# Expert loop of a mixture-of-experts block: up product of block g+2 ahead of the down product of block g

**Profiler page.** How to read it: one execution, slowest core, us unless ns; L and a number is a source line. 1 busy time by engine, 2 the same in 40 slices (tenths; PEclk the granted TensorE clock), 3 DMA queues, 4 the chain that set the end, 5 groups by cost and what they waited for, 6 DMA issues and landing times.

```text
span 1445.4 us, 36666 instructions
## 1 busy us (share of the span) xinstructions
PE 1309.0 (91%) x13312; PEld 631.0 (44%) x13313; DVE 662.1 (46%) x2249; ACT 286.8 (20%) x571; POOL 288.3 (20%) x456
## 2 busy tenths in 40 slices
PE   4999998889558998899999999998899899999992
PEld 3656665544323443344444444443344344444441
DVE  2014334633544555355555555554355455555555
ACT  3002224411111111111111111221121111111111
POOL 5400000000012222122222222222122222222221
PEclk9999999799679999899999999999999999999997
DMA  8520003336467999999999998999999999999994
GB/s 315 152 51 1 1 0 115 124 116 262 167 248 292 416 420 416 421 416 417 416 416 419 417 418 315 378 410 417 421 416 417 422 417 418 418 417 416 416 416 172
DMA packets 59808, 459.65 MB, mean 318 GB/s; under 512 B 8420, under 2 KB 8804, under 8 KB 27012
## 3 DMA queue, kind: packets, MB, share of 16 engines
q1 hardware_dynamic: 51220, 436.63, 73.1%
q0 software_dynamic: 8176, 22.36, 5.9%
q10 hardware_dynamic: 384, 0.26, 0.1%
HBM read 440.72 MB, written 18.51 MB: 318 GB/s over the span
## 4 chain that ended last, share of the span: by engine, by line
PE 83%; DMA 9%; DVE 4%; issue 2%; ACT 1%; POOL 0%; SPq 0%; DVEq 0%; POOLq 0%; ACTq 0%
PE PS L1489 36%; PE PS L1516 18%; DMA sb_arena<-in_w 7%; PE PS L1196 4%; PE PS L1202 4%; PE PS L1386 4%; PE PS L1526 2%; PE PS L1199 2%; PE PS L1200 2%; PE PS L1464 1%; PE PS L1369 1%; PE PS L1532 1%; PE PS L1496 1%; PE PS L1298 1%; PE PS L1247 1%
## 5 line engine op out<-in xcount | busy, mean ns | idle before, releaser
L1489 PE MATMUL PS<-sb_arena,sb_work 128*32 128x512 f32 x5184 | 585.2, 602 | 36.4 <-DMA sb_arena<-in_w 29.8
L1489 PEld LDWEIGHTS PS<-sb_arena,sb_work 128*32 128x32 f32 x5184 | 174.0, 111 | 397.9 <-issue 347.0
L1516 PE MATMUL PS<-sb_arena,sb_work 128*32 128x256 f32 x5184 | 296.5, 380 | 4.6
L1099 DVE TENSOR_SCALAR sb_work<-PS 128x256 f32<-128x256 f32 x81 | 34.4, 425 | 398.0 <-PE PS L1496 398.0
L1516 PEld LDWEIGHTS PS<-sb_arena,sb_work 128*32 128x32 f32 x5184 | 166.2, 110 | 111.1 <-issue 19.4
L755 ACT ACTIVATE sb_work<-PS 128x256 f32<-128x256 f32 x81 | 31.1, 384 | 811.0 <-PE PS L1526 811.0
L1112 DVE TENSOR_SCALAR sb_work<-PS,sb_gates 32x256 f32<-32x256 f32 x324 | 155.0, 478 | 10.0 <-PE PS L1516 0.7
L522 POOL TENSOR_TENSOR sb_sm<-sb_sm 128x1 f32<-128x1 f32 x85 | 16.9, 199 | 691.5 <-DVE sb_gidx L1090 691.5
L1067 DVE TENSOR_SCALAR sb_slots<-sb_ca,sb_b,sb_rk 128x128 bf16<-128x128 f32 x344 | 97.2, 373 | 64.6 <-issue 64.6
L531 POOL DMA_INDIRECT accd<-sb_work,sb_sidc x81 | 111.1, 1371 | 12.5 <-issue 0.9
L753 ACT ACT_TABLE_LOAD x81 | 103.9, 1283 | 1.4
(11 more groups left out here) (242 smaller groups left out, 1153.8 us busy)
## 6 DMA issues: line engine op xcount, KB each, us to landing
sb_arena<-in_w SPq DMA_DIRECT2D x192, 2048.0 KB, 20.0
sb_arena<-in_w_in SPq DMA_DIRECT2D x6, 2048.0 KB, 21.5
sb_arena<-in_x SPq DMA_DIRECT2D x8, 512.0 KB, 7.0
sb_arena<-in_w_out SPq DMA_DIRECT2D x2, 2048.0 KB, 11.5
accd<-sb_arena SPq DMA_DIRECT2D x4, 512.0 KB, 6.8
xfd<-sb_arena SPq DMA_DIRECT2D x4, 512.0 KB, 5.0
sb_arena<-accd SPq DMA_DIRECT2D x4, 512.0 KB, 5.2
out<-sb_arena SPq DMA_DIRECT2D x4, 512.0 KB, 2.7
```

The lines of the kernel that those rows point to most:

```text
L1489: last = mm(PS[group(c), b, :].rearrange("p (a n) -> p a n", a=2), xT[:, k % 2, group(k // 2)], w[:, k, :, c, :], start=k == 0, stop=False)
L1516: last = mm(PS[group(n), 4, 0:QD], actT[:, k % 2, group(k // 2)], w[:, k, n * QD:(n + 1) * QD], start=False, stop=k == KT - 1)
```

**Timings so far.**

| | us |
|---|---|
| median of 3 runs (lowest, highest) | 1449.11 (1448.54, 1452.64) |
| the profiled execution: its own time | 1447.24 |
| the profiled execution: span of its profile | 1445.4 |
| TensorE busy (share of the span) | 1309.0 (91%) |
| VectorE busy | 662.1 (46%) |
| ScalarE busy | 286.8 (20%) |
| GpSimd busy | 288.3 (20%) |
| up product (L1489), busy | 585.2 |
| up product, idle before it for weights by DMA | 29.8 |
| down product (L1516), busy | 296.5 |
| down product, idle before it | 4.6 |
| w1 and w2 chunks, 2048 KB each, median from issue to landing | 20.0 |
| SyncE's queue waiting for down products (L460) | 400.8 |
| SyncE's queue waiting for up products (L455) | 288.8 |

**Reference program.**

```python
def clamped_swiglu(hu):
    gate, lin = hu[..., :D_FF], hu[..., D_FF:]
    gate = jnp.minimum(gate, 7.0)
    lin = jnp.clip(lin, -7.0, 7.0)
    return gate * jax.nn.sigmoid(1.702 * gate) * (lin + 1.0)

def moe(h, ...):                     # tokens sorted by expert, padded to blocks
    ...
    def expert_block(args):
        tok, e = args
        xb = xf[tok]
        act = clamped_swiglu(xb @ w1[e] + b1[e])     # w1[e]: 1024 x 2048
        return act @ w2[e] + b2[e]                   # w2[e]: 1024 x 1024
    ...                              # rows times gate, summed into their tokens
```

**Change tried.** On TensorE the loop of block g turns its hidden rows, then runs the up product of g+2, then turns the gathered rows of g+3, runs the list product of g+5, and last the bias and down product of g. The gathers, the lists of rows and the copies of turned rows run one block further ahead to fit. The one-hot selector of the expert's bias is split in two, one for the up product and one for the down product, with a semaphore each. The order of the weight loads on SyncE and the two places for weights stay as they are.

```diff
@@ gpsimd
-            for n in (2, 3, 4):
+            for n in (2, 3, 4, 5):
                 pool.wait_ge(xT_done, n - 1)
                 gather(n, n % 2)
...
-                        pool.wait_ge(xT_done, g + 3)
-                        gather(g + 4, 1 - b)
+                        pool.wait_ge(xT_done, g + 4)
+                        gather(g + 5, b)
@@ scalar
-                        xT_copy(g + 2, b)
+                        xT_copy(g + 3)
@@ vector
                             hidden(g + 1, 1 - b)
                         dve.nop()
-                        slot_rows(g + 4, b, i + 2)
-                        slot_list(g + 5)
+                        up_selector(g + 3, 1 - b)
+                        slot_rows(g + 5, 1 - b, i + (2 + b))
+                        slot_list(g + 6)
                         outputs(g, b)
-                        selector(g + 2, b)
+                        down_selector(g + 1, 1 - b)
@@ tensor
-            def finish_block(g, at_place, par, b, i):
+            def turn_hidden(g, b):
 
                 pe.wait_ge(act_ready, g + 1)
                 for j in range(2):
                     last = nc.tensor.transpose(PS[:, 6, j * P:(j + 1) * P], pairs(gat[b], j), ident)
                 last.then_inc(actT_done, 1)
-                turn_x(g + 2, b, i + 1)
-                slot_product(g + 4)
-                pe.wait_ge(sel_ready, g + 2)
+
+            def output_bias(g, b):
+
+                pe.wait_ge(seld_ready, g + 1)
                 for n in range(Q):
-                    mm(PS[group(n), 4, 0:QD], selb[:, b, :], ball[:, 2 * D + n * QD:2 * D + (n + 1) * QD],
+                    mm(PS[group(n), 4, 0:QD], seld[:, b, :], ball[:, 2 * D + n * QD:2 * D + (n + 1) * QD],
                        start=True, stop=False)
                 pe.wait_ge(actT_ready, g + 1)
-                down(g, at_place, par)
...
             up(0, 0, 0, 0)
+            slot_product(2)
             turn_x(1, 1, 0)
+            up_of(1, places_of(1)[0], 1)
             slot_product(3)
-            up_of(1, places_of(1)[0], 1)
+            turn_x(2, 0, 1)
+            slot_product(4)
             with pe.Fori(0, (MAXBLK + 1) // 2) as i:
                 for b in range(2):
                     g = 2 * i + b
                     with pe.If(g < nb):
                         here, following = places_of(g)
-                        with pe.If(here % 2 == 0):
-                            finish_block(g, here, 0, b, i)
-                        with pe.Else():
-                            finish_block(g, here, 1, b, i)
-                        pe.nop()
+                        turn_hidden(g, b)
                         with pe.If(g + 2 < nb):
                             up_of(g + 2, following, b)
+                        pe.nop()
+                        turn_x(g + 3, 1 - b, i + (1 + b))
+                        slot_product(g + 5)
+                        output_bias(g, b)
+                        with pe.If(here % 2 == 0):
+                            down(g, here, 0)
+                        with pe.Else():
+                            down(g, here, 1)
                         pe.nop()
```

More of the change, by code:

```diff
@@ L281, in build @@
         slots = sb("slots", [P, TT, P], BF16)
-        selb = sb("selb", [P, 2, SLOTS], BF16)
+        selb, seld = sb("selb", [P, 2, SLOTS], BF16), sb("seld", [P, 2, SLOTS], BF16)
         egf = sb("egf", [P, NG])
@@ L340, in build @@
         xg_in = [sem("xg_in0"), sem("xg_in1")]
-        xT_done, xT_ready, sel_ready = sem("xT_done"), sem("xT_ready"), sem("sel_ready")
+        xT_done, xT_ready = sem("xT_done"), sem("xT_ready")
+        sel_ready, seld_ready = sem("sel_ready"), sem("seld_ready")
         up_done, y_done = sem("up_done"), sem("y_done")
@@ L559, in _ @@
                     pool.nop()
-            pool.wait_ge(xg_in[0], (nb + 5) // 2 * 16)
-            pool.wait_ge(xg_in[1], (nb + 4) // 2 * 16)
+            pool.wait_ge(xg_in[0], (nb + 6) // 2 * 16)
+            pool.wait_ge(xg_in[1], (nb + 5) // 2 * 16)
             pool.wait_ge(y_out, nb * 16)
@@ L732, in _, with xT_copy @@
                     .then_inc(e4_ready, 1)
-            def xT_copy(n, b):
+            def xT_copy(n):
                 act.wait_ge(xT_done, n + 1)
@@ L745, in _ @@
             nb = act.value_load(btabi[0:1, NE - 1:NE], min_val=1, max_val=MAXBLK)
-            xT_copy(0, 0)
+            xT_copy(0)
+            xT_copy(1)
             sigmoid(0, 0)
-            xT_copy(1, 1)
+            xT_copy(2)
             with act.Fori(0, (MAXBLK + 1) // 2) as i:
@@ L1052, in _, with up_selector, down_selector @@
             nc.vector.memset(nx, 0.0).then_inc(tab_ready, 1)
-            def selector(n, b):
+            def up_selector(n, b):
                 nc.vector.tensor_scalar(selb[:, b, :], ca[:, C_EXP:C_EXP + 1].to_broadcast([P, SLOTS]),
                                         egf[:, bass.ds(n, 1)], None, ALU.is_equal).then_inc(sel_ready, 1)
+            def down_selector(n, b):
+                nc.vector.tensor_scalar(seld[:, b, :], ca[:, C_EXP:C_EXP + 1].to_broadcast([P, SLOTS]),
+                                        egf[:, bass.ds(n, 1)], None, ALU.is_equal).then_inc(seld_ready, 1)
             def slot_list(n):
@@ L1120, in _ @@
             slot_list(1)
-            selector(0, 0)
-            selector(1, 1)
+            up_selector(0, 0)
+            up_selector(1, 1)
             slot_rows(1, 1, 0)
@@ L1127, in _ @@
             hidden(0, 0)
+            up_selector(2, 0)
+            down_selector(0, 0)
             slot_rows(3, 1, 1)
             slot_list(4)
+            slot_rows(4, 0, 2)
+            slot_list(5)
             with dve.Fori(0, (MAXBLK + 1) // 2) as i:
@@ L1541, in _ @@
             slot_product(1)
-            pe.wait_ge(list_ready, 2)
-            slot_product(2)
             pe.wait_ge(xT_ready, 1)
             up(0, 0, 0, 0)
+            slot_product(2)
             turn_x(1, 1, 0)
+            up_of(1, places_of(1)[0], 1)
             slot_product(3)
-            up_of(1, places_of(1)[0], 1)
+            turn_x(2, 0, 1)
+            slot_product(4)
             with pe.Fori(0, (MAXBLK + 1) // 2) as i:
```

**Forecast.** The prediction took TensorE and the weight stream as both nearly full, with the stream running dry after the change. Added waits and one more down product, +50 us, less some 12, gave +38: 1486 us, range 1460 to 1508.

**After the run.** New time over old: 1.056, so slower.

The changed kernel takes 1532.92 us (median of 4 runs, 1526.43 to 1533.45) against 1449.75 us before: a ratio of 1.056, 95% interval 1.0528 to 1.0593. It is slower by 83 us. The profiled execution took 1533.45 us, with a span of 1531.3 us.

What follows compares the result with a forecast made beforehand.

Steps and rivals of the forecast that it cites:

- the direction: Whole kernel: the change makes it slower, chance 0.87; faster 0.07, within 0.3% 0.06.
- the mechanism: Weight stream: w2 issue moves from 20 to 31 us after w1's, so the stream idles up to 10 us without backlog.
- the waiting time: Weight waits: about +11 us each near 594 and 1020 us, +7 near 1147, +4 at four other pairs of 2-block experts.
- The term for one more down product behind the last up product: End of the loop: one more down product runs behind the last up product, +4.7 us.
- the gain on TensorE: Down product no longer follows 1.10 us behind its turn: 0.1 to 0.2 us a block, 8 to 16 us over 81 blocks.
- the queue: SyncE issues in order: w1 places of a 2-block expert, offered after 23.6 us, queue behind w2 issued at 31 us.
- 38 us forecast: Whole kernel: added waits and the last down product, together +50 us, less some 12 us of TensorE's gain and slack.

**Why the prediction was wrong.**

**The main cause.** Up products (over w1) run one more block ahead of the down products (over w2), so the places of w2 are given back one block (11.78 us) later relative to the up products that wait for the next w1. In the kernel before, with nothing changed but SyncE's wait ahead of w2, put one block later, the time rose from 1449.0 to 1514.07 us: 65 us, where the change cost 83, with TensorE's order untouched. The weight stream had no slack for it (DMA share 1.00 over 900 us of the loop before, 0.95 in that run). The other cost, branches behind a short piece of TensorE's work, was worth 15 us in the changed kernel; with these branches moved, 69 us remain (1517.92 against 1449.0 us).

**Right: the direction, the mechanism and, for the old block, the waiting time.** The prediction had the stream run dry and put 45 us on new waits (11 near 594 and near 1020 us of the trace, 7 near 1147, 4 at each of four pairs of two-block experts). In the run with the later wait for w2 alone, TensorE's idle time ahead of the two products grew by 44.0 us, and the extra time lay where it was put: 14.3 us, 12.6 us, 11.0 us, and four times 5.4 to 8.0 us, slow matmuls included, by the distances from one block's turn (the two matmuls that turn the hidden rows) to the next one's, against before. In the changed kernel itself, with its longer block, the waits for weights grew by only 23.0 us (29.8 to 52.8); with the branches moved and a block of 11.85 us they grew by 32.7 (to 62.5). So the agreement is with the block of 11.78 us that the prediction worked with, not with the block that the change made. The term for one more down product behind the last up product, 4.7 us, came to 6.8: from the end of the last up product to the end of the span it went from 37.0 to 43.8 us.

**Wrong: what a wait costs beyond its idle time.** The prediction counted a wait as the time in which the stream had run dry, and put nothing on the work behind it. The 5184 matmuls of each product also became slower, by 20.2 us together in the run with the later wait for w2 alone. There, behind a wait of 3.71 us, 16 matmuls took 3.64 us instead of 1.92, with a granted clock of 0.66 in the stretch of 10 us against 1.00 in one ahead of it. The trace of before had this at its own waits: the granted clock was 0.91 in the stretch of 40 us from 980 us, and behind a wait of 3.75 us 16 matmuls took 3.40 us:
```profile
1005.15 3.40 PE L1489 MATMUL PS<-sb_arena,sb_work 128*32 128x512 f32 x16 [3.75 <-DMA sb_arena<-in_w]
```
The prediction put no price on it. The Trainium skill, in "TensorE: Matmul & The Clock Gate", section "HAM oscillation — how this bites in real kernels", tells of a kernel in which a wait for DMA throttles TensorE, so that the work behind the wait starts at the half clock; the 3.64 us beside 1.92 us agree.

**Wrong: the gain on TensorE.** The prediction took 0.1 to 0.2 us a block as a gain, from the gap of 1.10 us ahead of the down product, 8 to 16 us in all, and took some 12 us off for this and for slack. The block became longer: 12.34 us against 11.78 us. Two things were missed.
- Most of the 1.10 us was work: the turn of the hidden rows alone is 0.34 us, and it moved to the other side of the down product. From up to down product it went from 8.30 to 7.85 us, so only about 0.11 us (8.30 - 7.85 - 0.34) was a wait; it was lost again in the two new neighbours (0.43 us from turn to up product where 0.34 us had been, and 3.56 us from down product to turn where the next up product came after 3.48).
- The change put two branches behind that short turn. TensorE's sequencer resolved them while nothing was left to run: 24.7 us of waits for "issue" (time in which the engine waited for nothing that the profile shows) ahead of the up product, in 63 places, which the kernel before did not have but for one (5.3 us). Another 7.7 us of "issue" stand ahead of the turns of the hidden rows, in 25 places. With the same order of products and the loop cut so that the branches stand behind the long products, the waits for "issue" ahead of the up product fell to 3.8 us, the block was 11.85 us and the time 1517.92 us, 15 us less. The Trainium skill, in "Advanced Engine Details and Errata", section "Control Flow Timing", gives about 108 ns for a compare-and-branch. Two of them are 0.22 us by that page, an estimate; the traces show 0.37 us on average (0.80 against 0.43 us from turn to up product), so the measured cost is the larger one.

Together: 38 us forecast, 20 us for slow matmuls not counted, and 27 us where a gain of 12 became a loss of 15, make 85 us; measured are 83. That this fits so well is in part luck: the terms come from runs with one edit each, and they overlap. In the changed kernel itself, 70 of the 80 distances from turn to turn are within 1 us of before and 37.2 us longer in all, most of them for the branches; the other ten, at the two ends and at the long waits, are 42.6 us longer. With the branches moved, some 39 us of longer blocks go (0.49 us over 80 blocks), yet the time falls by only 15, as waits for weights and slow matmuls grow: the up product's matmuls are 22.4 us slower than before (607.6 against 585.2 us), where in the changed kernel they are 14.2.

**Half right: the queue.** The prediction said that the next w1 queues behind the w2 that waits. With w2 in a queue of its own the changed kernel fell from 1532.92 to 1507.31 us, and with the branches moved as well from 1517.92 to 1499.36 us. So the queueing is 20 to 23 us (by the ratios to before); 58 and 50 us stay in these two, where no w1 stands behind a w2. By the distances from turn to turn, 38.8 of the 58 us are the longer block, and the up product waits for weights no longer than before (29.7 us); of the 50 us, 12.7 are the slightly longer block and 33.3 lie where the long waits are. That these 33 us come from the longer hold on the places of w2 by itself is not shown: no run took that hold away with the new order of products kept. Swapping the order in the one queue (next w1 ahead of this w2) was no help, 1536.64 us: the up product's waits for weights fell to 19.0 us, and the down product waited 40.5 us for w2 instead.

**What to carry to other kernels.**

Running one stage further ahead lengthens the time between two reads of the same item, and whatever buffer the later read frees is held that much longer. Here the stream into those buffers was at a share of 1.00, and a release one block later cost 65 us even though the kernel before waited only 4.6 us ahead of the down products that free them. The shortest test of such a change is to delay the release alone in the old kernel (one wait, `last + 1`). Look for idle time where a branch follows a short piece of TensorE's work (moving two such branches gave 15 us here), and price a wait by its idle time plus the slow matmuls behind it (here 44.0 and 20.2 us).

**What was not expected of the hardware.**

- Waits of a few microseconds on TensorE, spread over a loop in which it is otherwise busy, cost nearly half as much again in slow matmuls: 20.2 us for 44.0 us of new idle time, with a granted clock of 0.66 in a stretch of 10 us around one of them.
- The loop's test and a register load cost nothing behind an up product of 64 matmuls: with both there the next turn started 7.20 us after the up product's start, in the kernel before, and with neither there 7.22 us, in the changed one. Behind a turn of two matmuls two branches cost 0.07 to 0.6 us (0.50 to 1.05 us from turn to up product, against 0.43 us).
